# When the first two blocks of an input projection's weight are requested in a hybrid RG-LRU and Conformer layer

## Chip, cores and metric

One Trainium2 chip, eight cores. All cores run the same program on different data: four sequences, two halves of 1,024 tokens each. The metric is the device time in microseconds (us) of the slowest core.

## What is computed

```
h = concat([meta_tokens, x], axis=1)            # x: 4 x 2048 x 2048 float32, 16 meta tokens
hn = rms_norm(h, pre_norm_w)
z = hn @ w_in + b_in                            # 2048 -> 5120 columns
x_lru, g_lru, u_conf, g_conf = split(z)         # 1024, 1024, 2048, 1024 columns
xc = causal_depthwise_conv(x_lru, width 4)
y_lru = rg_lru(xc, ...) * silu(g_lru)
y_conf = conformer_conv(u_conf, ...) * silu(g_conf)
y = concat([y_lru, y_conf], axis=-1) @ w_out
h = h + rms_norm(y, post_norm_w)
return h[:, N_META:]
```

## The kernel before

The program is written by hand, engine by engine: each engine has its own list of instructions, and semaphores order them between engines. A core owns 1,024 tokens and also computes 1,040 tokens ahead of them, since the recurrence starts there.

**The x tiles.** The tokens come in 17 tiles of 128 (the seventh, which holds the halo for the convolution, has 32 rows). A full tile is 128x2048 float32, 1,024 KB, and goes into one of four buffers `xs`. `load_x(i)` on SyncE (SP) issues it (L1328): the first two at once, every later one when tile i-2 has landed (L1327), and from the fifth on also when its buffer has been read by ScalarE and VectorE (L1324, L1325). For each tile ScalarE squares and sums it (`squares`, L643) and takes a root (L647), VectorE takes the reciprocal (L888) and writes the normalised bfloat16 tile (`scale`, L892), TensorE transposes it in 16 pieces (L330), and ScalarE (L652) and VectorE (L898) each copy one half of the result to `hnt`. On ScalarE `squares(i)` stands ahead of the copy of tile i-1, except for i = 2, where that copy stands first. Tiles are counted from 0 in this text.

**The w_in blocks.** w_in is cut into 40 blocks of 128 columns, each 128x2048. GpSimd (POOL) issues them by `load_win(q)` (L1240); the source is float32, 1,024 KB, the destination `win` bfloat16, 512 KB. Its queue is q0, software_dynamic, in the profile; SyncE's is q1, hardware_dynamic; both use the core's 16 DMA engines. There are ten buffers: six `win` and four `wine`. Block 0 is issued when `vecs` (the bias and norm vectors, SyncE's first DMA) has landed, block 1 when x tile 0 has landed. Blocks 2 to 5 are each issued when block q-2 has landed. Blocks 6 to 9 follow when x tile 8 has landed, and then the gates' weights.

**The first products.** TensorE's order is written out. It first spreads the pre-norm row over the partitions (L385, `nrow`, copied to `npre` by VectorE, L926), then transposes tile 0, multiplies it with block 0 and with block 1, transposes tile 1, multiplies it with both, multiplies tiles 0 and 1 with block 2, and so on (`glu_part`, L339): tiles are used as they come, against four blocks that stay. After the transposes of tile 5 the first whole 512-token products follow, and later stages (convolutions, gates, scans, output projection) run without a further wait on an x tile that the prediction speaks of.

What orders block 0 and block 1 on GpSimd:

```
            e.wait_ge(S.d_vecs, 16)
            load_win(0)
            e.wait_ge(S.d_x0, 16)
            load_win(1)
            for q in range(2, NWIN):
                e.wait_ge(d_win[q - 2], 16)
                load_win(q)
```

and what orders the x tiles on SyncE (in `load_x`):

```
                if 2 <= i < 9:
                    e.wait_ge(d_x[(i - 2) % 4], 16 * ((i - 2) // 4 + 1))
                e.dma_start(out=XS[i % 4][0:rows(i), :], in_=x_src(i)).then_inc(d_x[i % 4], 16)
```

Of the kernel before, what the change touches and what calls it, by code (L numbers as in the profile page):

```python
# [63 lines left out]
def chain_n(own, j, t):  # L64

    return 5 * j + (3 if own else 0) + t + 1
# [47 lines left out]
def win_slot(q):  # L114

    return q if q < 10 else (q - 10) % NWIN
# [7 lines left out]
def win_prev(q):  # L124

    return q - 10 if q < 16 else q - NWIN


def win_free(S, q):

    if q < 16:
        return (S.t_ubh if q % 2 == 0 else S.t_uah), q // 2 + 1
    if q < 32:
        return (S.t_xo if q % 2 == 0 else S.t_g), 2 * ((q - 16) // 2) + 2
    return S.t_gc, 2 * (q - 32) + 2


def build_program():
# [39 lines left out]
    with stack:  # L178
        S = Sems()
# [1054 lines left out]
        @block.gpsimd  # L1234
        def _(e):
            def load_win(q):
                if q >= 10:
                    sem, v = win_free(S, win_prev(q))
                    e.wait_ge(sem, v)
                e.dma_start(out=WIN[win_slot(q)], in_=win_d[WIN_COL[q]]).then_inc(d_win[win_slot(q)], 16)  # L1240

            def load_wout(cc):
                e.dma_start(out=WOUT[cc], in_=wout_d[cc * 128:(cc + 1) * 128, :]).then_inc(d_wout[cc // 4], 16)

            def cast_xc(own, j, t):
                t0, n = (OT if own else PT)[t]
                e.wait_ge(S.v_xc, chain_n(own, j, t))
                e.tensor_copy(out=(XCBO if own else XCBP)[:, t0:t0 + n],  # L1248
                              in_=(XO if own else XP)[:, t0:t0 + n]).then_inc(S.p_xcb, 1)

            def taps(g4):
                if g4 >= 2:
                    e.wait_ge(S.t_c31, g4 - 1)
                e.dma_start(out=DG[g4 % 2], in_=taps_d[g4].rearrange("p (a b) -> p a b", b=16)).then_inc(d_dg[g4 % 2], 16)

            e.iota(iota_i, pattern=[[1, 128]], base=0, channel_multiplier=-1).then_inc(S.p_iota, 1)
            e.iota(iota_b, pattern=[[16, 8], [0, 16]], base=0, channel_multiplier=-1).then_inc(S.p_iota, 1)
            e.wait_ge(S.d_vecs, 16)
            load_win(0)
            e.wait_ge(S.d_x0, 16)  # L1260
            load_win(1)
            for q in range(2, NWIN):
                e.wait_ge(d_win[q - 2], 16)
                load_win(q)
            e.wait_ge(S.d_x0, 48)
            for q in range(NWIN, 10):
                load_win(q)
            e.dma_start(out=wga, in_=wga_d).then_inc(S.d_wga, 16)
            e.dma_start(out=wgx, in_=wgx_d).then_inc(S.d_wgx, 16)
            e.dma_start(out=dg4, in_=dg4_d).then_inc(S.d_dg4, 16)  # L1270
            for q in range(10, 22):
                if q in (10, 12, 14):
                    e.wait_ge(d_x[(q - 10) // 2], 64)
                if q == 19:
                    e.wait_ge(S.v_hb, 17)
                    e.wait_ge(S.a_sq, 17)
                    taps(0)
                    taps(1)
                load_win(q)
            for j in range(8):  # L1280
                if j > 0:
                    cast_xc(True, j - 1, 0)
                    cast_xc(True, j - 1, 1)
                if j < 7:
                    taps(2 * j + 2)
                load_win(23 + 2 * j)
                cast_xc(False, j, 0)
                cast_xc(False, j, 1)
                cast_xc(False, j, 2)
                load_win(22 + 2 * j)  # L1290
                if j < 7:
                    taps(2 * j + 3)
            e.wait_ge(S.t_xp, 24)
            for ci in range(8):
                e.dma_start(out=PW[ci], in_=pw_d[ci * 128:(ci + 1) * 128, :]).then_inc(S.d_pw, 16)

            cast_xc(True, 7, 0)
            cast_xc(True, 7, 1)
            load_win(38)
            load_win(39)  # L1300
            e.wait_ge(S.t_sq, 1)
            load_wout(0)
            load_wout(1)
            e.wait_ge(S.t_cv, 40)
            load_wout(2)
            load_wout(3)
            e.wait_ge(S.t_gx, 40)
            load_wout(4)
            e.wait_ge(S.t_gc, 6)
            load_wout(5)  # L1310
            for m in range(4):
                e.wait_ge(S.t_gc, 2 * (3 + m) + 2)
                load_wout(6 + m)
                if m < 3:
                    e.wait_ge(S.t_t1, 2 * m + 2)
                    load_wout(10 + 2 * m)
                    load_wout(11 + 2 * m)
# [151 lines left out]
```

## Time and profile before

| | |
|---|---|
| median of 3 runs | 611.79 us (611.58 to 612.38) |
| the profiled execution | 612.12 us |
| its slowest core's span (core 0) | 610.6 us |
| spans of the eight cores | 605.3 to 610.6 us |
| TensorE (PE) busy | 575.5 us, 94% |
| VectorE (DVE) busy | 339.9 us, 56% |
| ScalarE (ACT) busy | 295.5 us, 48% |
| GpSimd (POOL) busy | 85.7 us, 14% |
| read from HBM on core 0 | 115.82 MB |

The profile shows one execution. Times in its rows are microseconds from the span's start. The span runs from the first to the last instruction of a core; the time of the execution is 1.52 us more than the span of core 0. A busy share is a mean over the span: in the first 15 us, the first of 40 slices, PE is busy four tenths of the time, and from the fourth on nine tenths or more nearly throughout.

### The profile page before, as it was taken

What the parts mean: (1) busy time and instruction counts of PE and PEld (TensorE: products, weight loads), DVE (VectorE), ACT (ScalarE), POOL (GpSimd) and SP (SyncE); (2) the same over time, 40 slices, a digit from 0 to 9 for tenths busy, and PEclk for the clock granted to TensorE, in tenths of its full rate; (3) what the DMA queues carried; (4) which work ended last, traced back from release to release, by engine and by line L of the source; (5) the groups of instructions that cost most, each with busy time, mean ns of one, the idle gap of its engine ahead of it and who ended that gap; (6) DMA issues with size and microseconds to landing.
All of it is one profiled execution on the core that took longest, in us unless ns stands there. A gap on an engine that the chain in (4) does not pass through costs nothing.

```text
span 610.6 us, 10940 instructions; the slowest of 8 cores (605.3 to 610.6 us)
## 1 busy us (share of the span) xinstructions
PE 575.5 (94%) x3816; PEld 319.8 (52%) x3872; DVE 339.9 (56%) x500; ACT 295.5 (48%) x450; POOL 85.7 (14%) x129
## 2 busy tenths in 40 slices
PE   4579999999999999999999999999799999999994
PEld 1568855555455555555555555554455444444442
DVE  4255546551124586878787787839435715344443
ACT  2449466651124657576757667528992004221211
POOL 1002000000102141322313140622120000000000
PEclk9979999999999999999999999999899999999998
DMA  7998999954899464444444453399995403334442
GB/s 177 221 239 241 220 226 236 235 120 89 154 170 166 79 105 78 86 77 78 79 79 78 79 87 70 60 161 168 168 173 116 191 1 138 137 139 137 164 175 77
DMA packets 30407, 83.57 MB, mean 137 GB/s; under 512 B 11249, under 2 KB 11377, under 8 KB 26993
## 3 DMA queue, kind: packets, MB, share of 16 engines
q0 software_dynamic: 11952, 43.52, 42.5%
q1 hardware_dynamic: 18402, 39.34, 20.8%
q8 instruction: 33, 0.54, 0.4%
q14 instruction: 20, 0.16, 0.1%
HBM read 115.82 MB, written 10.55 MB: 207 GB/s over the span
## 4 chain that ended last, share of the span: by engine, by line
PE 86%; DMA 5%; DVE 4%; issue 3%; ACT 1%; DVEq 0%; SPq 0%; ACTq 0%
PE ps L339 50%; PE ps L613 18%; DMA xs<-xo 5%; PE ps L604 4%; PE ps L467 4%; PE ps L494 3%; PE ps L330 2%; DVE c L1148 1%; PE ps L477 1%; PE ps L481 1%; PE ps L563 1%; DVE c L1155 1%; PE ps L551 0%; DVE hnb L892 0%; DVE ip L1045 0%
## 5 line engine op out<-in xcount | busy, mean ns | idle before, releaser
L339 PE MATMUL ps<-hnt,win 128*128 128x512 bf16 (+3 forms) x1456 | 262.1, 335 | 10.8 <-ACT hnt L652 3.9
L339 PEld LDWEIGHTS ps<-hnt,win 128*128 128x128 bf16 x1488 | 130.2, 100 | 122.2 <-issue 11.3
L848 ACT ACTIVATE jk<-ps 128x512 bf16<-128x512 f32 x32 | 19.1, 597 | 109.6 <-PE ps L613 109.3
L339 PE MATMUL ps<-hntp,win 128*128 128x346 bf16 (+2 forms) x576 | 66.0, 266 | 1.2 <-issue 1.1
L613 PE MATMUL ps<-wout,yl 128*128 128x512 bf16 x251 | 59.6, 379 | 0.3
L613 PE MATMUL ps<-wout,yc 128*128 128x512 bf16 x251 | 59.4, 379 | 0.3
L339 PEld LDWEIGHTS ps<-hntp,win 128*128 128x128 bf16 x576 | 42.8, 97 | 21.9 <-issue 1.4
L1208 DVE TENSOR_TENSOR outt<-ps,npost 128x512 f32<-128x512 f32 x32 | 22.0, 690 | 45.5 <-ACT jk L848 45.0
L1240 POOL DMA_DIRECT2D win<-w_in_r x36 | 19.2, 535 | 192.0 <-PE ps L339 113.3
L643 ACT ACTIVATE jk<-xs 128x2048 bf16<-128x2048 f32 (+1 forms) x17 | 32.4, 1906 | 25.2 <-DMA xs<-xo 20.5
L892 DVE SCALAR_TENSOR_TENSOR hnb<-xs,vecs,npre 128x2048 bf16<-128x2048 f32 (+1 forms) x17 | 40.0, 2351 | 1.8
L613 PEld LDWEIGHTS ps<-wout,yc 128*128 128x128 bf16 x256 | 25.1, 98 | 30.2
L613 PEld LDWEIGHTS ps<-wout,yl 128*128 128x128 bf16 x256 | 25.0, 98 | 30.2
L1248 POOL CAST xcbp<-xmp 128x346 bf16<-128x346 f32 (+1 forms) x24 | 30.9, 1288 | 24.3 <-DVE xmp L1025 24.2
L905 DVE SCALAR_TENSOR_TENSOR v<-ps,vecs,sg 128x512 bf16<-128x512 f32 x16 | 11.9, 749 | 35.7 <-PE ps L339 33.9
L467 PE MATMUL ps<-xl,dg__59 128*128 128x346 bf16 (+2 forms) x153 | 30.4, 336 | 0.4
L777 ACT ACTIVATE csq<-c 128x512 f32<-128x512 f32 x16 | 10.1, 630 | 38.7 <-DVE c L1091 38.7
L742 ACT ACTIVATE rp<-ps,vecs 128x346 f32<-128x346 f32 (+1 forms) x24 | 13.2, 549 | 30.5 <-DVE vecs L1054 16.6
L339 PE MATMUL ps<-hnt,wine 128*128 128x512 bf16 x124 | 27.4, 379 | 0.2
L604 PE MATMUL ps<-st,pw 128*128 128x512 bf16 x125 | 27.5, 379 | 0.2
L824 ACT ACTIVATE sprime<-c,vecs 128x128 bf16<-128x128 f32 x64 | 25.5, 498 | 2.2 <-DVE c L1155 2.2
L330 PE MATMUL ps<-ident,hnb 128*128 128x128 bf16 (+1 forms) x272 | 19.6, 230 | 6.3 <-DVE hnb L892 5.8
(128 smaller groups left out, 696.8 us busy)
## 6 DMA issues: line engine op xcount, KB each, us to landing
win<-w_in_r POOLq DMA_DIRECT2D x36, 512.0 KB, 8.6
dg<-taps POOLq DMA_DIRECT2D x16, 640.0 KB, 7.7
xs<-xo SPq DMA_DIRECT2D x8, 1024.0 KB, 12.8
xs<-xp SPq DMA_DIRECT2D x8, 1024.0 KB, 15.8
wout<-w_out POOLq DMA_DIRECT2D x16, 512.0 KB, 12.5
xe<-xo SPq DMA_DIRECT2D x8, 1024.0 KB, 5.3
out<-outt SPq DMA_DIRECT2D x32, 256.0 KB, 2.1
vd<-v SPq DMA_DIRECT2D x8, 264.0 KB, 10.1
```

The costliest lines, as they stand in the source:

```text
L330: ins = e.transpose(out=PST[TB + k // 8][:, k % 8, 0:n], in_=HNB[i % 3][0:n, k * 128:(k + 1) * 128], identity=ident[0:n, 0:n])
L339: ins = e.matmul(out, lhsT=WIN[win_slot(q)][:, k, :], rhs=rhs(k), start=(k == 0), stop=(k == KT - 1))
L467: ins = e.matmul(b[:, 0:n], lhsT=dg4[:, j * 4 + k, :], rhs=XL[j % 2][:, o + k:o + k + n], start=(k == 0), stop=(k == 3))
L604: ins = e.matmul(PSB[PW_BANK[m % 8]], lhsT=PW[ci][:, co * 128:(co + 1) * 128], rhs=ST[:, ci, 4 * hh:4 * hh + 4, :].rearrange("p a b -> p ( ...
L613: return e.matmul(PSB[(i % 2) * 4 + dsl], lhsT=y[:, cc % 8, i * 128:(i + 1) * 128], rhs=WOUT[cc][:, dsl * 512:(dsl + 1) * 512], start=(cc ...
L643: e.activation(out=JK[0:n, :], in_=XS[i % 4][0:n, :], func=AF.Square, accum_out=SQ[i]).then_inc(S.a_sq, 1)
L824: e.activation(out=SP_[:, g, :], in_=C[:, g, :], func=AF.Silu, bias=vcol("lnbP", g), scale=vcol("lnwP", g)).then_inc(S.a_s, 1)
L848: e.activation(out=JK2, in_=PSB[(i % 2) * 4 + dsl], func=AF.Square, accum_out=OSQ[i][:, dsl:dsl + 1]).then_inc(S.a_osq, 1)
L892: e.scalar_tensor_tensor(out=HNB[i % 3][0:n, :], in0=XS[i % 4][0:n, :], scalar=RS[i], in1=NPRE[0:n, :], op0=ALU.mult, op1=ALU.mult).then_i ...
L1208: e.tensor_tensor(out=OUTT[i % 2][:, sl], in0=PSB[(i % 2) * 4 + dsl], in1=NPOST[:, sl], op=ALU.mult).then_inc(S.v_on, 1)
L1240: e.dma_start(out=WIN[win_slot(q)], in_=win_d[WIN_COL[q]]).then_inc(d_win[win_slot(q)], 16)
L1248: e.tensor_copy(out=(XCBO if own else XCBP)[:, t0:t0 + n], in_=(XO if own else XP)[:, t0:t0 + n]).then_inc(S.p_xcb, 1)
```

## The change

GpSimd issues block 0 right after its two iotas, without a wait. It then waits for `vecs`, where before it waited for x tile 0, and issues block 1. Blocks 2 to 5 keep their rule. No instruction is added or removed but one wait.

```
             e.iota(iota_i, pattern=[[1, 128]], base=0, channel_multiplier=-1).then_inc(S.p_iota, 1)
             e.iota(iota_b, pattern=[[16, 8], [0, 16]], base=0, channel_multiplier=-1).then_inc(S.p_iota, 1)
+            load_win(0)
             e.wait_ge(S.d_vecs, 16)
-            load_win(0)
-            e.wait_ge(S.d_x0, 16)
             load_win(1)
             for q in range(2, NWIN):
                 e.wait_ge(d_win[q - 2], 16)
```

The list of GpSimd at its start, before (win_63 is the buffer of block 0, win_64 that of block 1, and so on; what a row waits for stands in brackets, by the semaphore's name):

```order
L1257 IOTA iota_b 128x128
L1240 DMA win_63<-w_in_r 128x2048 [waits s_d_vecs]
L1240 DMA win_64<-w_in_r 128x2048 [waits s_d_x0]
L1240 DMA win_65<-w_in_r 128x2048 [waits s_d_win0]
L1240 DMA win_66<-w_in_r 128x2048 [waits s_d_win1]
```

The same place of GpSimd's list with the change:

```order
L1257 IOTA iota_b 128x128
L1240 DMA win_63<-w_in_r 128x2048
L1240 DMA win_64<-w_in_r 128x2048 [waits s_d_vecs]
L1240 DMA win_65<-w_in_r 128x2048 [waits s_d_win0]
L1240 DMA win_66<-w_in_r 128x2048 [waits s_d_win1]
```

The order is the same; only the waits of the first two DMAs differ. The lists of the other engines and of SyncE's queue are unchanged.

## Rows read from the trace of the kernel before

**Rows 1.** Spans and mean granted TensorE clock of three cores.

```profile
core 0: 610.6 us, clock 0.988
core 1: 605.5 us, clock 0.994
...
core 3: 609.2 us, clock 0.994
```

**Rows 2.** Timeline, transposes of tile 5, cores 0, 1, 3: start, us, engine, line.

```profile
53.16 1.05 PE L330 MATMUL ps<-ident,hnb 128*128 128x128 bf16 x16 [0.72 <-DVE hnb L892]
...
48.16 1.05 PE L330 MATMUL ps<-ident,hnb 128*128 128x128 bf16 x16 [0.87 <-DVE hnb L892]
...
51.79 1.05 PE L330 MATMUL ps<-ident,hnb 128*128 128x128 bf16 x16 [0.86 <-DVE hnb L892]
```

**Rows 3.** The chain of waits up to 60 us, core 3: start, us, what.

```profile
2.36 14.02 DMA xs<-xo
...
16.44 15.16 DMA xs<-xo
...
31.66 13.91 DMA xs<-xo
```

**Rows 4.** Timeline of ScalarE, core 0: squares of tiles 0, 1, 3, 4, 5.

```profile
9.42 1.91 ACT L643 ACTIVATE jk<-xs 128x2048 bf16<-128x2048 f32 x1 [6.50 <-DMA xs<-xo]
...
16.36 1.91 ACT L643 ACTIVATE jk<-xs 128x2048 bf16<-128x2048 f32 x1 [3.93 <-DMA xs<-xo]
...
33.48 1.91 ACT L643 ACTIVATE jk<-xs 128x2048 bf16<-128x2048 f32 x1 [3.52 <-DMA xs<-xo]
39.74 1.91 ACT L643 ACTIVATE jk<-xs 128x2048 bf16<-128x2048 f32 x1 [3.26 <-DMA xs<-xo]
46.78 1.91 ACT L643 ACTIVATE jk<-xs 128x2048 bf16<-128x2048 f32 x1 [3.26 <-DMA xs<-xo]
```

**Rows 5.** Timeline: squares of tile 5, core 3; tile 5, core 1; tile 4, core 5.

```profile
45.70 1.91 ACT L643 ACTIVATE jk<-xs 128x2048 bf16<-128x2048 f32 x1 [4.13 <-DMA xs<-xo]
...
42.07 1.91 ACT L643 ACTIVATE jk<-xs 128x2048 bf16<-128x2048 f32 x1 [3.56 <-DMA xs<-xo]
...
38.96 1.91 ACT L643 ACTIVATE jk<-xs 128x2048 bf16<-128x2048 f32 x1 [3.41 <-DMA xs<-xo]
```

**Rows 6.** Timeline, transposes of tile 4: core 5, then core 0.

```profile
45.05 1.05 PE L330 MATMUL ps<-ident,hnb 128*128 128x128 bf16 x16
...
47.80 1.06 PE L330 MATMUL ps<-ident,hnb 128*128 128x128 bf16 x16
```

**Rows 7.** Timeline of PE, core 0: tile 0 by block 1.

```profile
23.15 1.86 PE L339 MATMUL ps<-hnt,win 128*128 128x128 bf16 x16 [1.61 <-DMA win<-w_in_r]
```

**Rows 8.** Timeline of POOL, core 0: second iota; issues of blocks 0 and 6 to 9.

```profile
1.27 0.25 POOL L1257 IOTA iota_b<- 128x128 int32 x1
4.12 0.66 POOL L1240 DMA_DIRECT2D win<-w_in_r  x1 [2.60 <-DMA vecs<-vecs]
...
56.44 2.12 POOL L1240 DMA_DIRECT2D wine<-w_in_r  x4 [18.63 <-DMA xs<-xo]
```

**Rows 9.** DMA queues (packets, MB, share), core 0: 4:6, 6:10, 9:10 us, and 58.5:59 us.

```profile
q1 hardware_dynamic: 36, 0.29, 63.4%
...
q1 hardware_dynamic: 145, 1.06, 93.7%
...
q1 hardware_dynamic: 17, 0.14, 62.4%
q0 software_dynamic: 7, 0.03, 28.4%
...
q0 software_dynamic: 6, 0.02, 46.6%
```

**Rows 10.** Windows, core 0: busy time by engine, then PEclk, DMA share, GB/s.

```profile
36.00:42.00 6.00, 4.96 (x47) 4.99 (x48) 3.26 (x4) 2.48 (x4) 0.53 (x1) 0.51 1.01 242
...
44.00:47.00 3.00, 3.00 (x32) 2.16 (x31) 2.25 (x1) 0.21 (x1) 0.00 (x0) 1.00 0.67 137
```

More of the change, by code:

```diff
@@ L1257, in _ @@
             e.iota(iota_b, pattern=[[16, 8], [0, 16]], base=0, channel_multiplier=-1).then_inc(S.p_iota, 1)
+            load_win(0)
             e.wait_ge(S.d_vecs, 16)
-            load_win(0)
-            e.wait_ge(S.d_x0, 16)
             load_win(1)
```

## The prediction

> **What bounds the kernel now.** I read the cores first, since the slowest one is the metric. Core 0 has a span of 610.6 us, core 3 609.2, core 1 605.5 [rows 1]. Next I looked in the timeline for a point from which all cores take equally long. It is the transposes of tile 5: they start at 53.16, 51.79 and 48.16 us on cores 0, 3 and 1 [rows 2]. Span less start is 557.4, 557.4 and 557.3 us. So the 5.1 us between these cores arise before tile 5's transposes, and whatever the change does must show in that start. From there TensorE sets the end, and nothing behind it knows of blocks 0 and 1.
>
> The chain of waits says what comes before. On core 3 it is three transfers of x, 14.02, 15.16 and 13.91 us long: tile 1, then tile 3, issued when tile 1 had landed, then tile 5, issued when tile 3 had [rows 3]. Tile 5 is squared from 45.70 us on [rows 5], and its transposes start 6.09 us later [rows 2]. On core 1 this distance is 6.09 too (42.07 to 48.16) [rows 5, 2]. On core 0 tile 5 is there at 46.78 [rows 4], which would give 52.87. It starts at 53.16, because tile 4's transposes come only at 47.80 [rows 6], and from them to tile 5's it is 5.36 us. They are late since core 0's granted clock is 0.51 from 36 to 42 us, the level of 1.2 GHz [rows 10]. Tile 4 has the same distance from landing to transposes where its landing decides: 6.09 us on core 5 (38.96 to 45.05) [rows 5, 6].
>
> So the start of tile 5's transposes is the later of two: tile 5's squares plus 6.09, and tile 4's squares plus 6.09 plus 5.36. On core 0 that is 52.87, and 39.74 + 11.45 = 51.19 [rows 4]. The x stream is the bound. The weights are not: they cost PE one visible wait early, 1.61 us for block 1 at 23.15 [rows 7].
>
> **The change part by part.** No instruction comes or goes. Two waits on GpSimd change.
>
> *Block 0 without the wait for vecs.* GpSimd is free at 1.52 us (second iota, 1.27 + 0.25), and the DMA was issued at 4.12 [rows 8], so it comes 2.6 us earlier. That is ahead of SyncE's x tiles on the clock, but what counts is when its packets flow. Before, q0 has its first packets in the microsecond from 9 us on: 7 there, so none in 6 to 9 [rows 9]. (Of the 1.06 MB that q1 moved in 6 to 10 us, 0.14 MB belong to that last microsecond.) This is 5.0 us behind the issue. If that lag stays, they now come at 6.5 us.
>
> *Block 1 after vecs instead of tile 0.* It can be issued at about 4 us, where before it had to wait for tile 0's landing at 9.4 [rows 4]. Block 0 is still in flight then, so q0's line is longer but not faster; the start of the stream stays with block 0.
>
> *What it displaces.* While q1 runs alone it moves (1.06 - 0.14) / 3 = 0.31 MB per us in 6 to 9 us; in the microsecond in which q0 joins it moves 0.14 MB [rows 9]. So from the first packet of q0 on, x has half. Moving that point from 9.1 to 6.5 us takes 2.6 x 0.31 / 2 = 0.40 MB from the x stream. Its pace beside q0 is two tiles of 1.05 MB in 13.30 us (33.48 to 46.78) [rows 4], 0.158 MB per us, so tiles 0 to 4 land 0.40 / 0.158 = 2.5 us later. Call this delay D. It is not caught up while both streams run, since each always has two transfers outstanding.
>
> Its bounds: D is 0 if q0's first packets wait for tile 0 to drain rather than for a fixed time. If the lag is only 2.1 us, as for blocks 6 to 9 (issued 56.44, first packets after 58.5 [rows 8, 9]), they come at 3.6 us and x loses (0.29 + 0.92) / 2 = 0.60 MB, D = 3.8 us. I take 2.5, as the 5.0 us lag was measured at this place. Against it stands a gain below zero: the DMA engines were used 63% in 4 to 6 us [rows 9], so up to 0.7 us of their time could be won there.
>
> The Trainium skill weighs on this point in DMA: Bandwidth & Descriptors, section Queues, rings and completion order: an engine goes round-robin between the queue rows that have work, packet by packet. By that, the x tiles lose half as soon as q0 has packets, which speaks against this change; the halving in the row above agrees.
>
> *What is given back.* The sum of bytes is the same. At 36 to 42 us the DMA share is 1.01, at 44 to 47 it falls to 0.67 [rows 10]: there blocks 0 to 5 and tiles 0 to 5 end together. Now q0 ends 2.5 us sooner and x gets the engines alone. So tile 5, the last of this stretch, lands as before: 46.78, less 0 to 0.7 us.
>
> *PE's wait for block 1* (1.61 us) goes. What is late next is tile 1: its squares come at 16.36 + 2.5, and the copies that let PE use tile 0 stand behind them on ScalarE. Even where tile 1's transposes come earlier, tile 3's landing holds ScalarE (it waited 3.52 us for it) [rows 4]. I cost this gain at nothing; tile 3's landing hides it.
>
> *The sum, core 0.* Tile 5: 52.2 to 52.9 us. Tile 4: 39.74 + 2.5 + 6.09 + 5.36 = 53.7 us. The later one decides: 53.7 against 53.16, 0.5 us more. Against the profiled execution's 612.12 this is 612.6. That execution is 0.33 us above the median of 611.79, so in terms of the median **612.3 us**. The limits in D: up to 2.0 us (53.16 - 51.19) nothing is lost.
>
> **The rivals.** A measurement of this kernel can tell about 0.2% from no change, 1.2 us: "same" is 610.6 to 613.0.
>
> *R1. Slower: q0 starts early and the x tiles pay.* With D = 3.8 tile 4's route gives 51.19 + 3.8 = 55.0 us, 1.8 us more: 613.6 us. It decides from D = 2.0 and is slower by over 0.2% from D = 3.2 (q0's first packets before about 5 us). For it: the 2.1 us lag later in the trace. Against: in the place that matters, the first transfer of the queue, the lag was 5.0 us. By the Trainium skill (DMA: Bandwidth & Descriptors, Specifications) the first byte of a GpSimd transfer comes about 1 us behind; by that page q0 would flow from some 2.5 us, before any of the bytes counted above, and the time would be this rival's.
>
> *R2. The change moves no bytes.* q0's first packets stay at 9 us because tile 0's packets stand ahead. Then only issue times move: 611.8 us. For it: on core 0 tile 0's landing at 9.4 and q0's first packets fall within half a microsecond [rows 4, 9].
>
> *R3. Faster: cores 0 and 1 even out.* Tile 5 is there at 46.78 on core 0 and 42.07 on core 1 [rows 4, 5]. At their mean, 44.4, tile 5's transposes start at 50.5, 2.7 us earlier: 609.1 us. If only core 0 gains and core 3 stays, the slowest span is 609.2 [rows 1], 1.4 us less: 610.4. For it: the gap arises before tile 5, where the change acts, on cores with the same program in the same order. Against: nothing in the change treats the cores differently, and the gap could grow as well.
>
> *R4. Faster: the weights were the bound after all.* The 1.61 us come through to the end: 610.2 us. Against: ScalarE's waits for tiles 3, 4 and 5 stand between [rows 4].
>
> **How the numbers follow.** The forecast (D between 1 and 3.2) has 0.40, R2 0.15; both lie within 0.2%, so "same" has 0.55. R1 has 0.22. R3 has 0.18 and R4 0.05, together 0.23 for faster. The time is that of the forecast, 612.3. The range reaches up to R1 with its D of 3.8 and a little of what a gap that grows would add, 614.0, and down into R3, to 609.6, leaving out a full evening out.
>
> **What would show it.** In the changed kernel: q0's first packets at about 6.5 us; tile 0 landing 2 to 2.5 us later than the 9.4 us of before; tile 4's squares near 42.2 and tile 5's near 46.5 us on core 0; tile 5's transposes near 53.7; spans that are again these starts plus 557.4. If tile 0 and tile 1 land as before, D was zero and R2 holds. If span less start of tile 5's transposes differs from 557 on several cores, the whole frame is wrong: then something behind them depends on the weights. If tile 5 lands over 1 us earlier on the slow cores, bytes were not conserved as I assumed.

## The result, and the profile after

The changed kernel takes 614.26 us (median of 6 runs, 613.49 to 615.97), the kernel before 611.68 us beside it (6 runs, 611.05 to 612.38). The ratio is 1.0044, 95% interval 1.003 to 1.0057: slower by 2.6 us, outside the predicted range. Some executions run with a lower granted clock on part of the cores and take several per cent longer; all times, ratios and mean spans below leave them out. The profiled execution took 614.68 us. Its slowest core is core 1 (span, mean granted clock), which was one of the fastest before [rows 1]. Core 0, the slowest before and the one that the prediction's sum was made for, is now the fastest.

```profile
core 0: 608.6 us, clock 0.994
core 1: 613.2 us, clock 0.986
...
core 3: 611.8 us, clock 0.988
```

First the place that the prediction took as its gauge, the transposes of tile 5, here in the timelines of cores 0, 1 and 3:

```profile
51.83 1.05 PE L330 MATMUL ps<-ident,hnb 128*128 128x128 bf16 x16 [0.72 <-DVE hnb L892]
...
54.56 1.05 PE L330 MATMUL ps<-ident,hnb 128*128 128x128 bf16 x16 [0.72 <-DVE hnb L892]
...
55.22 1.05 PE L330 MATMUL ps<-ident,hnb 128*128 128x128 bf16 x16 [0.87 <-DVE hnb L892]
```

They answer to [rows 2]. Span less start is 556.8, 558.6 and 556.6 us. It was 557.3 to 557.4 on three cores before; over all eight cores the mean of it is 557.3 before and 557.5 after. So on average what was lost was lost ahead of this point: the mean start over the eight cores went from 50.4 to 52.8 us, the latest one from 53.2 to 55.2. For the slowest core alone this is not the whole: core 1's start is 1.4 us behind that of core 0 before, its span 2.6 us longer. The other 1.2 us lie behind this point, within the scatter of span less start from core to core (556.6 to 558.6 here, 556.7 to 558.0 before). They were not followed up.

GpSimd's timeline on core 1 shows both issues (before, they were at 3.90 and 8.73 on this core):

```profile
1.64 0.66 POOL L1240 DMA_DIRECT2D win<-w_in_r  x1
...
4.23 0.53 POOL L1240 DMA_DIRECT2D win<-w_in_r  x1 [1.92 <-DMA vecs<-vecs]
```

The DMA view of core 1 (packets, MB, share of 16 engines) from 3 to 4 us, from 8 to 9 and from 44 to 47 us:

```profile
q0 software_dynamic: 13, 0.05, 159.6%
...
q0 software_dynamic: 18, 0.07, 48.2%
q1 hardware_dynamic: 17, 0.14, 46.4%
...
q1 hardware_dynamic: 81, 0.50, 66.9%
q0 software_dynamic: 11, 0.01, 2.2%
```

q0 has packets from the fourth microsecond on, not from 6.5 us. Over the eight cores its first ones come between 2.5 and 5.5 us, where before they came between 8 and 10. And from 8 to 9 us q1 moves 0.14 MB on this core, 0.15 on the mean of eight, where it moved 0.28 before. The squares of tiles 0, 1, 3, 4 and 5 on core 1 show what this did to the x stream:

```profile
13.21 1.91 ACT L643 ACTIVATE jk<-xs 128x2048 bf16<-128x2048 f32 x1 [10.28 <-DMA xs<-xo]
19.99 1.91 ACT L643 ACTIVATE jk<-xs 128x2048 bf16<-128x2048 f32 x1 [4.22 <-DMA xs<-xo]
...
35.61 1.91 ACT L643 ACTIVATE jk<-xs 128x2048 bf16<-128x2048 f32 x1 [3.30 <-DMA xs<-xo]
42.45 1.91 ACT L643 ACTIVATE jk<-xs 128x2048 bf16<-128x2048 f32 x1 [3.83 <-DMA xs<-xo]
48.33 1.91 ACT L643 ACTIVATE jk<-xs 128x2048 bf16<-128x2048 f32 x1 [2.88 <-DMA xs<-xo]
```

These answer to [rows 4, 5]. The gap between cores is large, so means are compared. Over eight cores, in us:

| squares start | tile 0 | tile 1 | tile 3 | tile 4 | tile 5 | transposes of tile 1 | of tile 5 |
|---|---|---|---|---|---|---|---|
| before | 9.1 | 15.3 | 30.8 | 37.4 | 44.0 | 23.9 | 50.4 |
| changed | 13.0 | 19.8 | 33.4 | 40.1 | 46.2 | 26.4 | 52.8 |

The DMA views of all eight cores give what had been moved by a given time, here as the mean of one core (q1 for x, with SyncE's small loads; q0 for w_in, counted at its float32 source, twice what the view shows):

| by | x, before | x, changed | x and w_in, before | changed |
|---|---|---|---|---|
| 9 us | 1.56 MB | 0.88 MB | 1.57 MB | 1.54 MB |
| 20 us | 2.84 | 2.50 | 4.87 | 4.92 |
| 42 us | 6.48 | 6.13 | 12.08 | 12.11 |
| 47 us | 7.19 | 6.88 | 13.48 | 13.18 |

Up to 42 us the two kernels move the same bytes, and x is 0.35 MB behind. From 42 to 47 us the changed kernel moves 0.21 MB per us, the one before 0.28: q0 is nearly done, and tile 5 does not use what is free. The row above says the same of core 1: 0.50 MB in 3 us, at 67% of the engines' time. Behind tile 5 only tile 6 was in flight on q1, the one with 32 rows (256 KB, issued at 42.37 us on core 1), since tile 7 is issued when tile 5 has landed. From 44 to 48 us q1's share of the engines' time on core 1 falls from one microsecond to the next: 97%, 58%, 46%, 16%. Why the last part of a tile moves so slowly is not shown.

The chain of waits of core 1 begins as that of core 3 before [rows 3], only longer: tile 1 takes 17.48 us, tile 3 takes 15.56. From there the chain that ended last goes through PE to tile 5, not through a third tile.

```profile
2.37 17.48 DMA xs<-xo
...
19.91 15.56 DMA xs<-xo
...
39.17 3.57 PE ps L339 x32
```

PE ran at a lower clock there. Windows of core 3 (the last three columns: granted clock, DMA share, GB/s):

```profile
35.00:40.00 5.00, 1.70 (x23) 1.59 (x24) 1.89 (x5) 3.00 (x4) 0.00 (x0) 0.76 1.00 239
40.00:45.00 5.00, 5.00 (x55) 5.00 (x52) 1.86 (x3) 2.30 (x3) 0.00 (x0) 0.55 0.98 250
```

The granted clock fell towards 1.2 GHz while PE had been idle two thirds of the first window, waiting for x. Before, this happened on core 0 alone [rows 10]; now some window between 35 and 45 us is below 0.77 on six cores. On core 3 tile 4 (42.66) would allow its transposes at 48.75, and they come at 49.72, 1.0 us later: that much of core 3's delay goes with PE at the lower clock. On core 1 the clock had next to no effect on tile 5: its squares at 48.33 plus the usual 6.09 would give 54.42, and the transposes come at 54.56.

### The profile page after: what moved, and what is told of

Read it like the earlier page. It is cut to its first block, busy times and chain, and to the rows that moved or that the text cites. A ratio compares the mean times of both kernels' runs of the same rounds, so it can differ in the third digit from the quotient of the medians.

```text
span 613.2 us, 10995 instructions; the slowest of 8 cores (608.6 to 613.2 us)
## 1 busy us (share of the span) xinstructions
PE 578.3 (94%) x3872; PEld 318.9 (52%) x3872; DVE 339.7 (55%) x500; ACT 295.6 (48%) x450; POOL 85.7 (14%) x129
## 4 chain that ended last, share of the span: by engine, by line
PE 86%; DMA 5%; DVE 4%; issue 3%; ACT 1%; DVEq 0%; SPq 0%; ACTq 0%
PE ps L339 50%; PE ps L613 18%; DMA xs<-xo 5%; PE ps L604 5%; PE ps L467 4%; PE ps L494 3%; PE ps L330 2%; DVE c L1148 1%; PE ps L477 1%; PE ps L481 1%; PE ps L563 1%; DVE c L1155 1%; PE ps L551 0%; DVE hnb L892 0%; DVE ip L1045 0%
## 5 line engine op out<-in xcount | busy, mean ns | idle before, releaser
L339 PE MATMUL ps<-hnt,win 128*128 128x512 bf16 (+2 forms) x1488 | 267.5, 337 | 6.9 <-ACT hnt L652 4.2
L1208 DVE TENSOR_TENSOR outt<-ps,npost 128x512 f32<-128x512 f32 x32 | 22.0, 690 | 45.5 <-ACT jk L848 45.0
L643 ACT ACTIVATE jk<-xs 128x2048 bf16<-128x2048 f32 (+1 forms) x17 | 32.4, 1906 | 29.4 <-DMA xs<-xo 25.5
L467 PE MATMUL ps<-xl,dg__59 128*128 128x512 bf16 (+2 forms) x160 | 31.9, 338 | 0.0
## 6 DMA issues: line engine op xcount, KB each, us to landing
xs<-xp SPq DMA_DIRECT2D x8, 1024.0 KB, 15.8
```

Source lines behind the costliest of these rows:

```text
L339: ins = e.matmul(out, lhsT=WIN[win_slot(q)][:, k, :], rhs=rhs(k), start=(k == 0), stop=(k == KT - 1))
L467: ins = e.matmul(b[:, 0:n], lhsT=dg4[:, j * 4 + k, :], rhs=XL[j % 2][:, o + k:o + k + n], start=(k == 0), stop=(k == 3))
L643: e.activation(out=JK[0:n, :], in_=XS[i % 4][0:n, :], func=AF.Square, accum_out=SQ[i]).then_inc(S.a_sq, 1)
L1208: e.tensor_tensor(out=OUTT[i % 2][:, sl], in0=PSB[(i % 2) * 4 + dsl], in1=NPOST[:, sl], op=ALU.mult).then_inc(S.v_on, 1)
```

## The experiments

My theory, S: what decides is from when q0 has packets beside x. The x stream loses what w_in gains; the start of tile 5's transposes is the later of two, tile 1's transposes plus some 25.5 us and tile 5's squares plus 6.1. The rivals stand in the expectations. "Mean span" is the mean over eight cores and all runs of a kernel that the times count; it is steadier (within 0.2 us) than the slowest core. The kernel before had a mean span of 606.8 us beside e1 to e4, 606.6 beside e5 to e8, 607.7 beside e9 to e11 and 607.2 beside e12. So a mean span is read against that of its own group, as the kernel before itself moves by 1.2 us between groups; the ratios are taken so. The changed kernel had 610.2 in its six runs. e6 ran once and stands in the text only.

| run | time | ratio (interval) | mean span | tile 1's transposes | tile 5's squares | tile 5's transposes (latest) |
|---|---|---|---|---|---|---|
| e1 | 614.3 | 1.0052 (1.0031 to 1.0073) | 610.4 | 27.7 | 43.8 | 53.0 (55.6) |
| e2 | 612.5 | 1.0008 (0.9993 to 1.0024) | 606.8 | 23.1 | 43.2 | 49.7 (51.5) |
| e3 | 618.1 | 1.0103 (1.0081 to 1.0125) | 613.3 | 30.7 | 46.8 | 56.1 (57.4) |
| e4 | 610.9 | 0.9997 (0.9982 to 1.0011) | 606.4 | 23.6 | 39.7 | 49.1 (51.4) |
| e5 | 611.6 | 1.0012 (0.9998 to 1.0027) | 608.4 | 25.7 | 41.7 | 51.1 (52.1) |
| e7 | 610.3 | 0.9984 (0.9973 to 0.9996) | 607.5 | 24.9 | 41.2 | 50.4 (51.0) |
| e8 | 610.4 | 0.9999 (0.9985 to 1.0014) | 607.6 | 24.9 | 41.1 | 50.4 (50.8) |
| e9 | 611.5 | 0.9995 (0.9981 to 1.0009) | 608.4 | 25.4 | 41.5 | 50.9 (51.7) |
| e10 | 613.1 | 1.0009 (0.9997 to 1.0021) | 608.4 | 22.4 | 40.5 | 49.4 (52.2) |
| e11 | 613.0 | 1.0014 (1.0004 to 1.0024) | 609.3 | 26.4 | 45.5 | 52.0 (52.7) |
| e12 | 612.1 | 1.0007 (0.9992 to 1.0022) | 607.2 | 23.0 | 43.4 | 49.6 (52.2) |

The last three columns are mean starts in us over the eight cores of the profiled execution, with the latest core's in brackets. They are of one execution each. The same columns of the kernel before are 23.9, 44.0 and 50.4 (53.2), in an execution whose mean span was 607.7.

S can be tested on all of them, core by core. The later of its two starts, averaged over the eight cores, gives 50.4 for the kernel before, where 50.4 was measured, and 52.8 for the changed one, where 52.8 was. For e1 to e9, e11 and e12 it is off by at most 0.2 us. Only for e10 it fails, 48.0 against 49.4.

### The two halves of the change

e1, block 0 alone at once:

```
-            e.wait_ge(S.d_vecs, 16)
             load_win(0)
             e.wait_ge(S.d_x0, 16)
             load_win(1)
```

> Block 0 issued without a wait, block 1 after x tile 0 as before: the first half of the change alone. Theory S (what counts is from when q0 has packets beside x): q0's first packets at 3 to 4 us, tile 0 there at about 12 to 13.5 us instead of 8.3 to 9.9, mean start of tile 5's transposes within 0.7 us of the changed kernel's 52.8, time 613.5 to 614.5, 1.0025 to 1.0050 of before. Rival W (two blocks in flight at once take more from x than one): most of the loss is block 1's, time within 1 us of before, 611.0 to 612.8.

The loss is all here, 1.0052, and tile 0 is there at 12.9 us, as S says. But the way to it is another than I wrote. Block 0 had landed by the time that tile 0 let block 1 go, at 13.15 us on core 0; q0 had run dry, and its next packets came only in the microsecond from 16. Tile 1 is squared at 15.8 us, nearly as before, and PE now waits for block 1 instead, as the timeline of core 0 shows:

```profile
26.55 1.86 PE L339 MATMUL ps<-hnt,win 128*128 128x128 bf16 x16 [3.08 <-DMA win<-w_in_r]
```

So e1 confirms that block 0's early issue costs the time, but here through the weights, and it says less than I wanted of the split.

e2, block 1 alone, directly behind block 0:

```
             e.wait_ge(S.d_vecs, 16)
             load_win(0)
-            e.wait_ge(S.d_x0, 16)
             load_win(1)
```

> Block 0 after the vectors as before, block 1 directly behind it: the second half of the change alone. Theory S: q0's first packets stay where they were, at 8 to 9.5 us, since block 0 is issued as before; tile 0 as before, time within 1 us of before (610.8 to 612.8). Rival W: tile 0 as before, but tile 1 and 3 land over 1 us later and the time is 613 or more.

No difference: 606.8 against 606.8 us mean span, tiles 0 and 1 at 8.8 and 15.0. Two blocks in flight take no more from tiles 0 and 1 than one. Rival W is out.

e3, the other way, both blocks after tile 0:

```
-            e.wait_ge(S.d_vecs, 16)
-            load_win(0)
             e.wait_ge(S.d_x0, 16)
+            load_win(0)
             load_win(1)
```

> Both blocks only after x tile 0: the opposite direction. Theory S: q0's first packets at about 11 us instead of 9, x gains some 2 x 0.31 / 2 = 0.3 MB, tiles 1 to 4 up to 2 us earlier, but block 1 lands later (about 24 to 25 us) and holds the transposes of tile 1, so between 609.5 and 612. Rival (the weights are as urgent as x): 612.5 or more.

The rival wins clearly: 1.0103. Tile 1 is there at 12.3 us, 3 us earlier than before, and it is worth nothing, because the weights come too late. PE on core 7, first products with block 0 and with block 1:

```profile
23.52 1.86 PE L339 MATMUL ps<-hnt,win 128*128 128x128 bf16 x16 [6.51 <-DMA win<-w_in_r]
30.38 1.86 PE L339 MATMUL ps<-hnt,win 128*128 128x128 bf16 x16 [4.99 <-DMA win<-w_in_r]
```

The blocks were issued at 8.8 to 10.2 us over the eight cores and had their first packets between 13 and 15 us. The kernel before lies between two slopes: q0 earlier starves x, q0 later starves PE of block 1.

### When a q0 transfer gets its first packets

The flag is a small load of 128 rows of 4 bytes that SyncE issues behind tiles 0 and 1. e6, the flag's load moved ahead of block 0 on GpSimd, one run:

```
+            e.dma_start(out=vcol("flag"), in_=flag_d).then_inc(S.d_flag, 16)
             e.wait_ge(S.d_vecs, 16)
             load_win(0)
```

> The kernel before, with the small flag load issued by GpSimd at 1.5 us ahead of block 0, which is issued at about 4 us as before. It tells what the 5.0 us from block 0's issue to q0's first packets were. Theory B (a GpSimd transfer that starts beside a loaded SyncE queue waits for 4 to 5 us): block 0's packets still come at 8 to 9.5 us. Rival C (a cost of the first transfer on q0): the flag pays it, block 0's packets come at 6 to 6.7 us, and the time grows by 2 us or more.

The flag was the queue's first transfer, and block 0's packets still came late. Core 0 shows it best: the flag's packets run from 4 to 7 us, there is none on q0 from 7 to 8, and block 0, issued at 4.00, has its first after 8. It is not a cost of the first transfer. On the other cores the flag's packets run on into the microsecond from 7, so there block 0 may have waited for them. (Tile 0 came at 10.5 us on average, later than before; why is open. The run gave 611.4 us.)

e12 asks for the order instead. It is the changed kernel with one wait, which puts block 0 behind SyncE's issues of tiles 0 and 1, and of the flag:

```
+            e.wait_ge(S.v_set, 5)
             load_win(0)
             e.wait_ge(S.d_vecs, 16)
             load_win(1)
```

> The changed kernel with one more wait: GpSimd issues block 0 when VectorE has set its fifth constant, at about 2.9 us, so just behind the issues of x tiles 0 and 1 (1.9 to 2.7 us) instead of ahead of them. Theory B (a GpSimd transfer issued behind two x tiles waits 4 to 5 us for its first packets, one issued ahead of them does not): q0's first packets at 7 to 9 us, tile 0 lands within 1.5 us of before (9 to 10.6 us on average), mean span 606.5 to 608 where before has about 607. Rival (only the clock time of the issue counts): first packets at 5 to 5.5 us, tile 0 at 12 us or later, mean span 609 or more.

The wait ended later than I had read off (3.5 us, not 2.9), yet the answer is plain. Timeline and DMA view of core 0, the view from 8 to 9 us, the first microsecond with q0 packets on this core:

```profile
1.90 0.82 SPq L1328 DMA_DIRECT2D xs<-xo  x2
...
3.50 1.20 POOL L1240 DMA_DIRECT2D win<-w_in_r  x2 [1.96 <-DVE vecs L873]
```

```profile
q1 hardware_dynamic: 39, 0.23, 85.8%
q0 software_dynamic: 2, 0.01, 10.2%
```

On all eight cores the first packets came between 8.0 and 9.0 us, 4.5 to 5.5 us behind the issue. Issued 1.9 us earlier, at 1.63 and ahead of the tiles, they came 1 to 4 us behind it. Tile 0 is back at 8.9 us and the mean span at 607.2, that of before. So the changed kernel's loss hangs on block 0 being issued at 1.6 us, ahead of the first two x tiles, and on nothing else of the change. That it was issued 1.9 us later does not explain it by itself, as then its packets would have come by 7.4 us (5.5 and 1.9). But order and moment moved together in e12, so whether the rule is the order or what is in flight at the issue is not told apart, and what in the chip holds such a transfer back is not shown by any run.

### Where the loss goes through

e4 and e5 keep blocks 4 and 5, which nothing uses before tile 5's transposes, until tiles 4 and 5 have landed; e4 on the kernel before, e5 on the changed one:

```
             for q in range(2, NWIN):
                 e.wait_ge(d_win[q - 2], 16)
+                if q >= 4:
+                    e.wait_ge(d_x[q - 4], 32)
                 load_win(q)
```

> The kernel before, with block 4 issued only after x tile 4 and block 5 only after x tile 5 (neither is used before tile 5's transposes). Theory S with the last tile alone at a low rate: the x stream has the engines to itself from about 30 us, tiles 4 and 5 land 3 us earlier or more on the slow cores, tile 5's transposes start at 47.5 to 50 us everywhere, limited by TensorE's own chain, time 607 to 609.5. Rival (bytes are not what bounds: TensorE's chain or the clock is): less than 1 us gained, 610.8 to 612.5.

Tile 5 comes 4.3 us earlier on average, 39.7, and the time does not move: 0.9997; the mean span falls by 0.4 us. I had expected 607 to 609.5 us and was wrong. Core 5 shows what holds it now: block 1, then a chain of fixed length.

```profile
24.04 1.87 PE L339 MATMUL ps<-hnt,win 128*128 128x128 bf16 x16 [3.11 <-DMA win<-w_in_r]
...
25.70 1.91 PE L330 MATMUL ps<-ident,hnb 128*128 128x128 bf16 x16
...
39.68 1.05 PE L330 MATMUL ps<-ident,hnb 128*128 128x128 bf16 x16 [0.86 <-DVE hnb L892]
```

Tile 1's transposes at 25.70 lead to tile 5's at 51.35. By S, tile 5's landing decided before on five cores and tile 1's transposes on three (cores 2, 4 and 6). So the two bounds lay close together, which my prediction had missed when it costed the wait for block 1 at nothing.

> The changed kernel, with block 4 only after x tile 4 and block 5 only after x tile 5. Theory S now has two parts: the early loss of the x stream makes tile 1's transposes late (26.4 us on average instead of 23.9) and leaves tile 5 behind and alone at the end. This run removes the second part only: tile 5's squares at about 42 us on average, tile 5's transposes 25.4 to 25.8 us behind tile 1's, so at 51.7 to 52.5 us on every core; mean span 608.8 to 609.6, slowest-core time 611 to 612.6. Rival (the whole loss is tile 5's late landing): mean span back within 0.5 us of the kernel before, 606.3 to 607.3. Rival (the whole loss is the early part): no change against the changed kernel, mean span about 610.2.

Here the loss of the mean span shrinks but stays: 608.4, 1.85 us over the kernel before beside it, a little under what I wrote. Against e4, with the same late blocks, tile 1's transposes are 2.1 us later (25.7 to 23.6) and tile 5's 2.0 us (51.1 to 49.1). So with tile 5's late landing out of the way, the change still costs 2 us by tile 1 alone. The rest of the loss, some 1 us of mean span, is tile 5's late landing and what the clock adds. The metric, the slowest core, weighs the two otherwise. Its ratio falls from 1.0044 to 1.0012, an interval that includes no change, and the latest start from 55.2 to 52.1. On cores 1, 3, 4 and 7, the four with the latest starts in the changed kernel, it was tile 5's squares plus 6.1 that decided. So most of what the metric lost went through tile 5's late landing.

e7 and e8 move the flag's load behind tile 8 on SyncE; e8 has blocks 4 and 5 late too; e11 is the changed kernel with the flag late:

```
-            e.dma_start(out=vcol("flag"), in_=flag_d).then_inc(S.d_flag, 16)
-            for i in range(2, 13):
+            for i in range(2, 9):
+                load_x(i)
+            e.dma_start(out=vcol("flag"), in_=flag_d).then_inc(S.d_flag, 16)
+            for i in range(9, 13):
                 load_x(i)
```

> The kernel before, with the flag load moved behind x tile 8 on SyncE. If the many small packets of the flag hold up tile 1 and tile 2, tile 1 lands 0.5 to 2 us earlier, tile 1's transposes are still held by block 1, and tile 5 lands 1 us earlier: mean span 605.5 to 606.5. Rival (they only fill time that q0 uses anyway): within 0.3 us of before, 606.5 to 607.1.

Neither: the mean span rose by 0.9 us, and the time fell to 0.9984 (interval 0.9973 to 0.9996). The gap between the cores is nearly gone. Tile 5's transposes start within 49.8 to 51.0 us on all eight, where before it was 48.2 to 53.2; the slow cores gain 2 us and the fast ones lose 2. Over all runs the longest and the shortest span of an execution are 2.6 us apart on average, against 5.7 for the kernel before beside it. Tile 1 is no earlier (15.3), so the small packets don't hold it up.

> Blocks 4 and 5 late and the flag late together, on the kernel before. Theory S: tile 5 no longer bounds, so only an earlier tile 1 and block 1 help: mean span 604.5 to 606.3, time 608.5 to 610.8. Rival (what remains is set by block 1 alone): as with blocks 4 and 5 late alone, mean span 606.4, time 610.9.

The rival holds for the time, 610.4 us against 610.9 for e4; the mean span is 607.6.

> The changed kernel with the flag load late. It tells whether the change's loss hangs on the flag and on the gap between cores. Theory S: no, the x stream loses the same 0.4 to 0.6 MB: against the kernel before with the flag late (mean span 607.5, time 610.3) 1.5 to 3 us more, mean span 609 to 610.5, time 612 to 614. Rival (the loss is the flag's packets falling into a worse place): within 0.7 us of 607.5.

The absolute numbers (609.3, 613.0) are as S says. But the kernel before ran at 607.7 beside it. Read against their own groups, the mean span is 1.6 us over the kernel before here and 0.9 in e7, so with the flag late the change costs 0.6 us of mean span, or 0.3% by the ratios (1.0014 to 0.9984), against 0.44% with the flag in its old place. That the change still costs something is shown; S's 1.5 to 3 us are not.

### Towards a faster kernel

e9 is e8 with block 1 directly behind block 0. e10 adds that tile 2 is issued only when tile 1 has landed:

```
+                if i == 2:
+                    e.wait_ge(S.d_x1, 16)
-                if 2 <= i < 9:
+                elif 2 <= i < 9:
```

> Blocks 4 and 5 late, flag late, and block 1 directly behind block 0, which waits for the vectors as before. What bounds there now is block 1's landing (transposes of tile 1 at 24.9 us on average). If block 1 lands earlier because q0 runs on without a gap, tile 1's transposes come 0.5 to 1.5 us earlier and the mean span falls from 607.6 to 606.2 to 607.1. Rival (block 1's landing follows from q0's start alone, as with block 1 early alone): no change, 607.4 to 607.9.

No gain is to be seen: tile 1's transposes are at 25.4, and the ratio is 0.9995 against e8's 0.9999. The mean span, 608.4, is above the rival's 607.4 to 607.9, but so is that of the kernel before beside it.

> The previous one, with x tile 2 issued when tile 1 has landed instead of tile 0, so that blocks 0 and 1 have the engines nearly alone for some microseconds. Theory S (start of tile 5's transposes is the later of tile 1's transposes plus 25.5 and tile 5's squares plus 6.1): block 1 by about 20 us, tile 1's transposes at 22 to 23, tile 5's at 47.5 to 49.5, mean span 604.5 to 606.5, time 607 to 609.5. Rival (the later tiles pay for it): tile 3's landing bounds, tile 5's transposes at 50 us or later, mean span 607 or more.

It does what it should at the start, tile 1's transposes at 22.4 us on average, and loses it again in two ways. On cores 1, 5 and 7 PE waits long for the next block, block 2. Core 5, then core 4 for comparison:

```profile
31.14 3.57 PE L339 MATMUL ps<-hnt,win 128*128 128x256 bf16 x16 [3.89 <-DMA win<-w_in_r]
...
27.91 1.91 PE L339 MATMUL ps<-hnt,win 128*128 128x256 bf16 x16 [1.11 <-DMA win<-w_in_r]
```

The wait is 2.45 and 2.98 us on cores 1 and 7, and behind it the granted clock of all three is 0.50 to 0.67 from 30 to 35 us, where cores 0 and 4 have 1.00. On core 1 tile 3 is late as well (33.48). So the latest of tile 5's transposes are at 52.2; S has no term for block 2 and fails here. And on cores 0 and 4, where they start at 47.4, span less start is 560.4 and 562.9: with blocks 4 and 5 late, the 557 us do not hold any more. What bounds those cores was not followed up. No version beats the kernel before by more than e7's 0.16%.

## Why the prediction was wrong

**The frame held on average.** Mean span less start of tile 5's transposes is 557.3 and 557.5 us. The loss is in the landing of x, and the bytes are shared by halves once q0 has packets, as [rows 9] had shown. But the sum was made for core 0, and core 0 was not the one that paid: its transposes start at 51.83 us, not at 53.7. Which cores are slow changes from kernel to kernel, so a sum for one core says little of the slowest of eight.

Two steps of the prediction failed, the lag of q0 and "tile 5 lands as before". A third, the wait for block 1, was mis-sized by what they left.

**The first step that failed is q0's lag.** I wrote that the 5.0 us lag stays, since it was measured at this place, and put q0's first packets at 6.5 us. They came at 2.5 to 5.5. The lag belonged to being issued behind two x tiles, not to the queue: it stays at 4.5 to 5.5 us when block 0 is issued behind them (e12), and is not the first transfer's (e6). The diff moved block 0's issue from behind to ahead of tiles 0 and 1, and I had only used that it came 2.6 us earlier. This is rival R1's condition, and R1's outcome is what happened. Its price, 613.6 us, was 0.7 us short of 614.3, and came that close partly by luck: it rests on tile 4 landing 3.8 us late, which was 2.6, and on core 0. The Trainium skill's round-robin between queues (DMA: Bandwidth & Descriptors, Queues, rings and completion order) agrees with this trace as well: q1 has 46% and q0 48% from 8 to 9 us on core 1. The Trainium skill's about 1 us to the first byte of a GpSimd transfer (same page, Specifications) is the lower end of the 1 to 4 us of these traces, and was nearer than my row.

**The delay D** was 3.9 us for tile 0 and 4.5 for tile 1, above my upper bound of 3.8, and then 2.6 for tiles 3 and 4. That this is close to the 2.5 of the sum is luck: I had D constant, while x was 0.68 MB behind at 9 us and 0.34 at 20. It regained half, and what it regained came off a larger loss than I had put in.

**The second is "tile 5 lands as before"**, and for the slowest core it weighs more. The bytes moved are the same only up to 42 us. Then the last full tile, with only the 256 KB of tile 6 behind it, moves at 0.17 MB per us (0.50 MB in 3 us on core 1). q1 without q0 had moved 0.31 in 6 to 9 us [rows 9], with two full tiles in flight. Having the engines to itself gave x no faster end, and tile 5 lands 2.1 us late on average. On core 1 its squares come at 48.33, and 6.09 more is 54.42: that alone is 1.3 us behind the latest start of before, where the sum had 0.5. With blocks 4 and 5 out of its way (e5) the time is back within the interval of no change.

**PE's wait for block 1, costed at nothing:** right that its removal gained nothing, wrong on why. It is tile 1 itself, not tile 3's landing, that hides it. With D at 4.5 us tile 1's transposes start 2.4 us late, and since the chain from there to tile 5's is 25.5 us long and nearly as tight as the x stream, the early delay alone costs 2 us of mean span (e5 against e4). Nor was it the one visible wait for the weights: core 0 had a second, 0.61 us for block 2 at 30.46 us, before. In the changed kernel PE waits for no block up to 50 us on any core.

**Of the other rivals,** R2's moving no bytes is what e2 and e12 do, not the change. R3's evening out did happen, but through the flag (e7), and brought 0.16%, not 0.4%. R4 was half true: the weights were not the bound on the slow cores, but they are on all of them as soon as blocks 0 and 1 come later (e3) or tile 5 4.3 us earlier (e4).

**The clock** adds about 1 us on core 3, a term that I had not carried over to other cores than core 0.

## What to carry to other kernels

Before a transfer is moved earlier, ask what it then stands ahead of, and not only by how many microseconds it moves: a lag read from the trace belongs to what was in flight at that moment. While the DMA engines are full, a prefetch takes its bytes from the stream beside it, so the start-up is balanced between x and the weights, and a test to both sides (e1 and e3) finds that quickly. Where bytes are said to be given back later, check how fast the last transfer of the stretch runs with little beside it. Where the metric is the slowest of several cores, work the sum out for each of them.

## What the hardware showed unexpectedly

- A q0 transfer got its first packets 1 to 4 us behind its issue when it was issued ahead of two 1,024 KB tiles on q1, and 4 to 5.5 us behind it when issued behind them (kernel before, e12). In e3, issued when tile 0 had landed and tile 1 was in flight, it was 4 to 6 us. In e1 on core 0, issued at 13.15 us, it was over 3 us. Blocks 6 to 9 at 56.44 us had only 2.1 us [rows 8, 9], with x tiles in flight too, so it is not only whether q1 is loaded; the rule stays open.
- One load of 128 rows of 4 bytes on q1, behind the first two tiles, opens a gap of 5 us between cores that run the same program (tile 5's transposes 48.2 to 53.2 us with it early, 49.8 to 51.0 with it late; e8, e9 and e11, with it late, have 0.9 to 1.5 us between the first core and the last). How is open, and it is not the only way to such a gap, as e10 has 4.8 us with the flag late.
- The last part of a 1,024 KB tile, with one 256 KB tile behind it on q1 and q0 nearly done, moved at 0.17 MB per us and 67% of the engines' time on core 1 (44 to 47 us). q1 alone with two full tiles in flight had moved 0.31 [rows 9].
